# State-space outputs: step widths as a tile of their own, C.B multiplied last

**Profile.** How to read it: one execution, slowest core, us unless ns; L and a number is a source line. 1 busy time by engine, 2 the same in 40 slices (tenths; PEclk the granted TensorE clock), 3 DMA queues, 4 the chain that set the end, 5 groups by cost and what they waited for, 6 DMA issues and landing times. The chain is left out here.

```text
span 4229.5 us, 60578 instructions
## 1 busy us (share of the span) xinstructions
PE 3626.6 (86%) x23151; PEld 3040.4 (72%) x23151; DVE 1610.3 (38%) x2581; ACT 1187.9 (28%) x1970; POOL 1128.2 (27%) x688
## 2 busy tenths in 40 slices
PE   6899999774999999949989966888699369999996
PEld 3488888662999999939989952444455359989995
DVE  2256566337112111132034457788443531221122
ACT  2144444230222233232222210333211213222322
POOL 0100000200454455421100034333100025544552
PEclk8999999875999999969999987999799579999998
DMA  7100000237778887742122357232532457888785
GB/s 282 48 13 10 9 10 3 90 130 289 261 277 296 300 295 264 255 154 90 55 71 79 96 232 314 90 134 99 217 150 80 169 178 265 299 296 300 276 283 203
DMA packets 336636, 735.80 MB, mean 174 GB/s; under 512 B 24733, under 2 KB 82546, under 8 KB 317746
## 3 DMA queue, kind: packets, MB, share of 16 engines
q1 hardware_dynamic: 296464, 623.26, 40.5%
q0 software_dynamic: 25504, 73.15, 6.0%
q10 hardware_dynamic: 14594, 38.41, 2.3%
HBM read 635.78 MB, written 98.99 MB: 174 GB/s over the span
## 5 line engine op out<-in xcount | busy, mean ns | idle before, releaser
L1480 POOL TENSOR_TENSOR moe_wd_lo<-moe_wd,moe_wd_hi 128x2048 fp32r<-128x2048 f32 x128 | 575.7, 4533 | 12.6 <-ACT moe_wd_hi L1578 11.8
L1539 PE MATMUL banks<-moe_xT,mix_wg 128*128 128x144 f32 x4096 | 521.7, 287 | 3.3 <-ACT moe_xT L1572 3.3
L1539 PEld LDWEIGHTS banks<-moe_xT,mix_wg 128*128 128x128 f32 x4096 | 514.3, 191 | 6.8 <-issue 4.1
L1539 PE MATMUL banks<-moe_xT,mix_wu 128*128 128x144 f32 x4096 | 517.5, 286 | 0.0
L1539 PEld LDWEIGHTS banks<-moe_xT,mix_wu 128*128 128x128 f32 x4096 | 508.2, 190 | 0.0
L1638 DVE TENSOR_TENSOR moe_hid_p<-moe_sg,banks 128x96 f32<-128x96 f32 (+1 forms) x96 | 23.3, 243 | 884.9 <-ACT moe_sg L1594 884.9
L1578 ACT CAST moe_wd_hi<-moe_wd 128x2048 fp32r<-128x2048 f32 x128 | 236.5, 1896 | 34.1 <-DMA moe_wd<-in_moe_w_down 33.7
L1470 POOL DMA_INDIRECT res<-moe_sg,moe_id_s x32 | 51.8, 1619 | 710.7 <-DVE moe_sg L1656 710.7
L97 PE MATMUL banks<-moe_wd_hi,moe_hid_hi 128*128 128x512 f32 x512 | 205.8, 402 | 0.0
L97 PE MATMUL banks<-h_hi,conv_w_hi 128*128 128x384 f32 x576 | 195.0, 339 | 11.7 <-DVE conv_w_lo L2045 10.9
L98 PE MATMUL banks<-moe_wd_lo,moe_hid_hi 128*128 128x512 f32 x512 | 202.5, 395 | 0.0
(11 more groups left out here) (398 smaller groups left out, 7555.2 us busy)
## 6 DMA issues: line engine op xcount, KB each, us to landing
mix_wg<-in_moe_w_gate SPq DMA_DIRECT2D x64, 2048.0 KB, 8.0
mix_wu<-in_moe_w_up SPq DMA_DIRECT2D x64, 2048.0 KB, 12.8
moe_wd<-in_moe_w_down SPq DMA_DIRECT2D x64, 2048.0 KB, 14.7
states_x<-d_xs SPq DMA_DIRECT2D x18, 1024.0 KB, 11.9
d_hin<-states_h ACTq DMA_DIRECT2D x18, 1024.0 KB, 7.5
ssd_hin<-d_hin SPq DMA_DIRECT2D x18, 1024.0 KB, 9.9
start_m_w<-in_w_mod SPq DMA_DIRECT2D x16, 1024.0 KB, 8.7
topk_m_w<-in_w_mod SPq DMA_DIRECT2D x16, 1024.0 KB, 8.1
```

What stands on the lines that cost most here:

```text
L1480: pool.tensor_tensor(wd_lo[:, half, ks], wd[:, half, ks], wd_hi[:, half, ks].bitcast(F32), ALU.subtract).then_inc(dlo_ok, 1)
L1539: last = pe.matmul(PS[:, bank, CAP * (f - a):CAP * (f - a + 1)], w[:, f // 4, k, P * (f % 4):P * (f % 4) + P], xT[:, k, :], start=(k == 0) ...
```

**Old kernel.**

| what | value |
|---|---|
| median of 3 runs | 4230.82 us (4229.22 to 4230.97) |
| the profiled execution | 4231.05 us, of which the span of the profile is 4229.5 us |
| PE busy over the span | 86% |
| stage of the outputs, first select to last addition | 2620.06 to 2972.96 us |
| in that stage, a chunk | 37.6 us |

**Task.**

```python
a_cs = jnp.cumsum(dtc * a.reshape(g, r), axis=2)
seg = a_cs[:, :, :, None] - a_cs[:, :, None, :]
decay = jnp.exp(jnp.where(lower[:, :, None, None], seg, -jnp.inf))
cb = jnp.einsum('bcign,bcjgn->bcijg', cc, bc)
w = cb[..., None] * decay * dtc[:, :, None]
y_diag = jnp.einsum('bcijgr,bcjgrp->bcigrp', w, xc)
...
y_off = jnp.einsum('bcqgn,bcgrpn->bcqgrp', cc, h_in) * jnp.exp(a_cs)[..., None]
...
y = y_f + flip(y_b) + d_skip.astype(jnp.float32)[:, None] * x.astype(jnp.float32)
```

**Change tried.** Four things change in `ssm_outputs`. The factor that has no C.B in it is made by itself: `dd`, for each head a 128x128 tile that holds the forward dt on one side of the diagonal and the backward dt on the other, by ACT from the triangle `tri` (`widths`: dt_b + tri * (dt_f - dt_b)). DVE multiplies it by the decay and then by C.B straight out of PSUM, for all eight heads at once. The `cd` tile, the masked halves `cb` and the eight additions for each group are gone. The diagonal, which belongs to both directions, gets its second part through the skip weights: `own_steps` takes the diagonal of C.B once a chunk and writes `q.skips`, one set of skip weights for each chunk, which `gate` uses.

The steps are split into a high and a low half of type fp32r, as is `tri`; `build` issues four selects for each group and `segments` eight fp32r products. The order on the engines changes: `segments(n+1, 0)` goes ahead of the last group's other products, DVE runs `scaled(k)`, `weights(k+1)`, `summed(k)`, all sums of `wt` and x go to bank 0, and the loads have a semaphore for B and C, one for the states and one for x, in that order.

```diff
-        tri = st.sb("tri", [P, 2, P])
-        cb = st.sb("cb", [P, 2, 2, SG, P])
-
-        step = st.sb("step", [P, 2, 2, SH])
-        seg = st.sb("seg", [P, 2, 2, HPG, P])
-        cd = st.sb("cd", [P, 2, HPG, P])
+        tri = st.sb("tri", [P, 2, P], F32R)
+
+        da_hi, da_lo = st.sb("da_hi", [P, 2, NB, SH], F32R), st.sb("da_lo", [P, 2, NB, SH], F32R)
+        step = st.sb("step", [P, 2, 2, 2, SH])
+        seg = st.sb("seg", [P, 2, 2, 2, HPG, P], F32R)
+        ddt = st.sb("ddt", [P, NB, SH])
+        dd = st.sb("dd", [P, 2, HPG, P])
         wt = st.sb("wt", [P, 2, HPG, P])
+        own = st.sb("own", [P, SG, P])
+        cbd = st.sb("cbd", [P, SG])
...
-                    sp.dma_start(bT[:, u], g.bT.rearrange("(k p) t -> p k t", p=P)[:, :, rows]).then_inc(ld[u], 16)
-                    sp.dma_start(cT[:, u], g.cT.rearrange("(k p) t -> p k t", p=P)[:, :, rows]).then_inc(ld[u], 16)
-                    sp.dma_start(x[:, u], g.xs[rows, :]).then_inc(ld[u], 16)
+                    sp.dma_start(bT[:, u], g.bT.rearrange("(k p) t -> p k t", p=P)[:, :, rows]).then_inc(ld_c[u], 16)
+                    sp.dma_start(cT[:, u], g.cT.rearrange("(k p) t -> p k t", p=P)[:, :, rows]).then_inc(ld_c[u], 16)
                     for d in range(2):
-                        sp.dma_start(hin[:, u, d], g.hin[d, bass.ds(n, 1)].squeeze(0)).then_inc(ld[u], 16)
+                        sp.dma_start(hin[:, u, d], g.hin[d, bass.ds(n, 1)].squeeze(0)).then_inc(ld_h[u], 16)
+                    sp.dma_start(x[:, u], g.xs[rows, :]).then_inc(ld_x[u], 16)
...
                     for d in range(2):
                         pe.wait_ge(seg_ok, 8 * n + 2 * k + d + 1)
                         for half in range(2):
-                            last = pe.matmul(PS[:, 1 + 2 * (k % 2) + half, :], tri[:, d],
-                                             seg[:, k % 2, d, 4 * half:4 * half + 4].rearrange("p h i -> p (h i)"),
-                                             start=(d == 0), stop=(d == 1))
+                            for part in range(2):
+                                last = pe.matmul(PS[:, 1 + 2 * (k % 2) + half, :], tri[:, d],
+                                                 seg[:, k % 2, d, part, 4 * half:4 * half + 4].rearrange("p h i -> p (h i)"),
+                                                 start=(d + part == 0), stop=(d + part == 2))
                         last.then_inc(seg_mm, 1)
 
                 pe.wait_ge(tri_ok, 2)
+                segments(0, 0, first=True)
                 products(0, 0)
-                segments(0, 0, first=True)
 
                 def body(n, u, more):
                     for k in range(SG):
                         if k + 1 < SG:
                             segments(n, k + 1)
-
-                        pe.wait_ge(t_ok, 12 * n + max(0, 3 * k - 1))
+                        elif more:
+                            segments(n + 1, 0)
+                        if k == 0:
+                            wait_alone(pe, ld_h[u], 16 * n + 32 - 16 * u)
+
+                        pe.wait_ge(t_ok, 12 * n + 3 * k)
                         for d in range(2):
                             last = pe.matmul(PS[:, 6 + d, :], cT[:, u, k], hin[:, u, d, 512 * k:512 * k + 512], start=True, stop=True)
                         last.then_inc(off_mm, 1)
+                        pe.wait_ge(wt_ok, 4 * n + k + 1)
                         if more and k == SG - 1:
-                            pe.wait_ge(t_ok, 12 * n + 9)
+                            pe.wait_ge(own_ok, 4 * n + 1)
                             products(n + 1, 1 - u)
-                            segments(n + 1, 0)
-                        pe.wait_ge(wt_ok, 4 * n + k + 1)
+                        if k == 0:
+                            wait_alone(pe, ld_x[u], 8 * n + 16 - 8 * u)
+
+                        pe.wait_ge(t_ok, 12 * n + 3 * k + 1)
                         for h in range(HPG):
                             c0 = 512 * k + HD * h
-                            last = pe.matmul(PS[:, 5 - 5 * (k % 2), HD * h:HD * h + HD], wt[:, k % 2, h],
-                                             x[:, u, c0:c0 + HD], start=True, stop=True)
+                            last = pe.matmul(PS[:, 0, HD * h:HD * h + HD], wt[:, k % 2, h], x[:, u, c0:c0 + HD], start=True, stop=True)
                         last.then_inc(yd_mm, 1)
                 chunks(pe, body)
...
-                    pool.tensor_copy(step[:, u], q.da[:, :, bass.ds(n, 1), :].squeeze(2)).then_inc(step_ok, 1)
+                    for part, da in enumerate((da_hi, da_lo)):
+                        pool.tensor_copy(step[:, u, :, part], da[:, :, bass.ds(n, 1), :].squeeze(2).bitcast(F32)).then_inc(step_ok, 1)
...
-                        pool.affine_select(out=seg[:, k % 2, d],
-                                           in_=step[:, u, d, HPG * k:HPG * k + HPG].unsqueeze(2).to_broadcast([P, HPG, P]),
-                                           compare_op=ALU.is_ge, fill=0.0, base=0, pattern=[[0, HPG], [up, P]],
-                                           channel_multiplier=-up).then_inc(seg_ok, 1)
+                        for part in range(2):
+                            last = pool.affine_select(out=seg[:, k % 2, d, part],
+                                                      in_=step[:, u, d, part, HPG * k:HPG * k + HPG].unsqueeze(2).to_broadcast([P, HPG, P]),
+                                                      compare_op=ALU.is_ge, fill=0.0, base=0, pattern=[[0, HPG], [up, P]],
+                                                      channel_multiplier=-up)
+                        last.then_inc(seg_ok, 1)
...
+                pool.sem_inc(y_ok, 1)
+                pool.wait_ge(lo_ok, 1)
                 steps(0, 0)
                 build(0, 0, 0, first=True)
                 build(0, 0, 1, first=True)
...
-                def exps(n, u, k, first=False):
-                    c = 4 * n + k
-                    act.wait_ge(cb_ok, 2 * n + 2)
-                    if not first:
-                        act.wait_ge(wt_ok, c - 1)
+                def widths(n, k, before):
+
+                    act.wait_ge(wa_ok, before)
                     for h in range(HPG):
                         hh = HPG * k + h
-                        last = act.activation(cd[:, k % 2, h], cb[:, u, 1, k], ACT.Copy, scale=at(q.dt, 1, n, hh, hh + 1))
-                    last.then_inc(cd_ok, 1)
-                    act.wait_ge(seg_mm, 2 * c + 2)
+                        last = act.activation(dd[:, k % 2, h], tri[:, 1].bitcast(F32), ACT.Identity,
+                                              scale=ddt[:, bass.ds(n, 1), hh:hh + 1].squeeze(1), bias=at(q.dt, 1, n, hh, hh + 1))
+                    last.then_inc(dd_ok, 1)
+
+                def exps(n, k):
+                    act.wait_ge(seg_mm, 8 * n + 2 * k + 2)
                     act.activation(decay(k), decay(k), ACT.Exp).then_inc(ex_ok, 1)
...
-                exps(0, 0, 0, first=True)
+                act.copy(da_hi[:], q.da[:]).then_inc(hi_ok, 1)
+                act.wait_ge(tri_ok, 2)
+                act.wait_ge(ddt_ok, 1)
+                widths(0, 0, 0)
+                exps(0, 0)
+                widths(0, 1, 0)
 
                 def body(n, u, more):
-                    for k in range(1, SG):
-                        exps(n, u, k)
-                    if more:
-                        exps(n + 1, 1 - u, 0)
+                    for k in range(SG):
+                        if k + 1 < SG:
+                            exps(n, k + 1)
+                        elif more:
+                            exps(n + 1, 0)
+                        if k + 2 < SG:
+                            widths(n, k + 2, 4 * n + k + 1)
+                        elif more:
+                            widths(n + 1, k - 2, 4 * n + k + 1)
...
-                def masked(n, u):
-                    dve.wait_ge(cb_mm, n + 1)
-                    for d in range(2):
-                        dve.tensor_tensor(cb[:, u, d], PS[:, 5, :].rearrange("p (k i) -> p k i", k=SG),
-                                          (g.upper, g.lower)[d][:].unsqueeze(1).to_broadcast([P, SG, P]), ALU.mult).then_inc(cb_ok, 1)
-
-                def weights(n, u, k, free):
+                def weights(n, k, free):
                     c = 4 * n + k
                     dve.wait_ge(yd_mm, free)
-                    dve.wait_ge(cd_ok, c + 1)
-                    for h in range(HPG):
-                        hh = HPG * k + h
-                        last = dve.scalar_tensor_tensor(out=wt[:, k % 2, h], in0=cb[:, u, 0, k],
-                                                        scalar=at(q.dt, 0, n, hh, hh + 1), in1=cd[:, k % 2, h],
-                                                        op0=ALU.mult, op1=ALU.add)
-                    last.then_inc(cw_ok, 1)
-                    dve.wait_ge(cw_ok, c + 1)
+                    dve.wait_ge(dd_ok, c + 1)
                     dve.wait_ge(ex_ok, c + 1)
```

(85 more changed lines are left out.)

4 lines of the change are left out of this document (2 added, 2 removed).

**After the run.** Run time went down by 2.5%.

The changed kernel takes 4127.29 us (median of 4 runs, 4116.42 to 4131.21) against 4230.90 (median of 4) for the kernel before: 0.9751 of it, with a 95% interval from 0.9732 to 0.9770. The prediction was 4131, with 4104 to 4160 as its range.

The account below looks back on a forecast made before the run. DVE was taken as full in middle groups, with a PE-heavy group at each chunk's end. Gains of 14.7 us (first chunk), 77.6 (seven chunks) and 7.4 (last), together 99.7, from 4231.05 gave 4131 us, range 4104 to 4160.

Parts of the forecast that it names:

- DVE as the bound, and its new work: Middle groups: DVE full, 7.88 of 7.95 us; after the change two multiplications at 1.22 each, 18.5 us a chunk.
- The rival of a DVE slowed beside POOL: DVE's new multiplications slow beside busy POOL: 4161 us (7 in 100), or slower than before, 4248 (2 in 100).
- The split of the steps: PE and POOL, each group: eight fp32r segments products take 1.87 us against 3.65 in fp32; four selects at 1.06 each.
- The loop: Chain of waits from POOL's selects through PE and DVE to finish: 12.95 us for two groups, 26.5 a chunk.
- The first rival, POOL alone: POOL's own work alone sets the pace, 22.6 us a chunk; whole 4100 us; 8 in 100.
- own_steps hidden: DVE, once a chunk: own_steps' 1.7 us fits in 2.3 us free, costing nothing; uncovered, 15 us in all.
- The start: Stage start: loads landed no sooner than before, first y 4.4 us earlier; first chunk gains 14.7 us.
- The clock: PE's granted clock in the loop: down to 0.92 costs nothing; 0.85 costs some 2 us a chunk, 18.

Follow-up runs that it names:

- e5: Changed kernel with steps and triangle in undivided fp32 (two selects, eight fp32 records a group); 4142.1 us, 0.9791 of the kernel before.
- e6: Kernel before with only the fp32r split of steps and triangle (four selects), on old weights and order; 4266.4 us, 1.0090 of the kernel before.
- e2: Changed kernel with two selects a group: POOL builds the high half only, PE multiplies it twice, low half left out; 4093.4 us, one run.
- e4: Changed kernel with summed before the next weights, and own_steps' two small instructions done for all chunks after the loop; 4095.8 us, 0.9689 of before.
- e7: Changed kernel, DVE order kept, with own_steps' two small instructions done for all chunks after the loop; 4131.6 us, one run.
- e1: Changed kernel with DVE running summed(k) ahead of the next group's weights; 4116.6 us, 0.9739 of the kernel before.
- e3: Changed kernel with one semaphore for all loads, in the order of before (B, C, x, states); 4127.2 us, 0.9765 of the kernel before.
- e0: The changed kernel again with no edit, for a second trace and more times; 4119.5 us, 0.9745 of the kernel before.

**Why the prediction held, step by step.**

**DVE as the bound, and its new work.** Right. DVE's multiplications out of PSUM cost 1.21 to 1.22 with POOL beside them. The additions of two SBUF tiles were what POOL slows: 2.19 alone, 4.85 beside two selects and `finish`, 6.5 beside four and `finish`. The rival of a DVE slowed beside POOL falls for what reads PSUM, as rows 6 said. The Trainium skill has contention for instructions with two SBUF inputs or in a 2-port mode (GPSIMD Engine Reference, "Key points"), and the traces agree on both sides: 1213 to 1224 ns for the one kind, 193 against 1011 for the other. The Trainium skill's section "Architecture" of the same title says that POOL's one read port and one write port are both shared with DVE. Read so that every VectorE instruction contends, it does not agree with the 1213 to 1224 ns.

**The split of the steps.** Priced right for each engine (eight records a group at 0.26 where 0.233 was taken, a select at 1.06 start to start). What the prediction didn't say is that the split needs the new weights. Per chunk: the new weights alone 37.6 to 28.6 (e5), the split alone 37.6 to 42.7 (e6), both 26.1. The split gains 2.5 us beside the new weights and costs 5.1 beside the old.

**The loop.** Right. The chunk was forecast at 26.5 and measured at 26.1. The two copies take 0.36 start to start and not 0.60, which is 0.24 of the 0.4. The links as the prediction lists them add up to 12.85 us for two groups and not to its 12.95, which is 0.2 of a chunk. e2 takes one link out and gets the chunk to PE's bound; e4 takes out another and does the same. The first rival, POOL alone, fell: POOL waits 29.0 us for DVE in the seven chunks, and e4 gets under 26.1 with POOL's work unchanged.

**own_steps hidden.** Right for the changed kernel, where taking its two small instructions out gave nothing (e7). The margin was narrow: 2.0 us where I said 1.7, and up to 2.9 when it meets a select. In e1's tighter loop it cost about 2 us a chunk (25.4 against 23.5 in e4).

**The start.** The mis-sized term: 14.7 predicted for the first chunk, 21.3 measured. I gave the first `y` 4.4 us of gain; from the first load's issue it came at 19.4 where it had come at 31.7, a gain of 12.3. I let all loads land together at 14.2 us after the first issue, as the kernel before shows for the last of them, and the clock low behind that wait. B and C were there by 8.2, and with the earlier `segments` PE was at the 2.4 GHz level by the second group's; with both undone in e3, the first `y` comes 7.4 us later.

**The clock.** This failed. I wrote that a clock down to 0.92 costs nothing and that the groups' short gaps leave it at 1.00. In the first trace it was 1.00 in all seven chunks; in e0 it was 0.94 and 0.88 in three, at 1.4 to 3.4 us each. A mean over a chunk hides that the slow records stand in one place of the loop, and there each costs its full length. This took back part of what the start had given beyond the forecast. So the total of 4131 is nearer to the measured median than its terms are, and that is luck.

e2, e4 and e5, where PE is busy for 98 to 100% of the time, kept 1.00 in all seven chunks. DVE's order of the change kept it in the first trace and not in e0, e3 and e7, where three, one and five chunks fell below. In those three traces each of the ten slow stretches of the loop, one of them in e0's first chunk, stands at a group in which PE waited for `seg` twice running, 0.74 to 1.27 us and then 0.86 to 0.90. In the first trace the first of two such waits was never over 0.68. It isn't the whole answer: six such pairs from 0.74 us on were not followed by a slow stretch, one of 1.35 and 0.89 in e3 among them. In e1 two chunks fell to 0.94, behind a wait of 1.21 us for `wt` that its other five chunks have as well. What decides it is open.

**What to carry to other kernels.**

Before adding work to POOL, look at which DVE instructions read two SBUF tiles, and give them an operand in PSUM first. Then the added POOL work didn't slow DVE here (it still lengthened the loop: e2's two selects less gave 2.8 us a chunk); in the other order it cost 5.1. When every engine has slack, price the loop of waits between them, link by link; the order of independent work on DVE put two multiplications, 2.4 us, into each turn here. Take out one link and the next may hold: e1 alone gave 0.7 us a chunk of the 2.6 that e4 gave. A small instruction with two SBUF inputs cost about as much as the select beside it, so gather such ones at the end.

**What the runs showed of the hardware that was not expected.**

A DVE instruction of 32 columns with two SBUF inputs took 1.0 us, five times its 0.19, and near the length of one select (1.06). Eight DVE additions beside `finish` and four selects took 6.5 us in e6, three times the 2.19 they take alone, about one addition for each POOL instruction. The four selects beside them took 4.42 in place of 4.22: POOL gives up little and DVE much. Two gaps on PE of 1.27 and 0.86 us, the second 2 us behind the first, were followed by a stretch at the 1.2 GHz level in e0; gaps of 1.35 and 0.89 us in e3 were not.
